# A decoder block on eight cores: the own block's k and v, the carry products and the scan's input products in another order, and those products on 64 rows each

## The edit

On TensorE k and v of the own block and all carry products come ahead of gate 0, and the first input product directly behind them. Gates 0 and 1 follow it, and gates 2 and 3 both stand ahead of the turns. VectorE's list is arranged to match: own k before the third carry product, low pieces of q in two halves, one piece of g ahead of the first scan and three behind it. SBUF slots 2 and 5 change places for the two branch weights and for the two last expert query weights. Each input product of 128 rows by 512 columns becomes two of 64 rows by 256 columns, on rows 0 to 63 and 64 to 127, into a bank each that holds the real and the imaginary part; the masked input `um` and the scan's products are laid out for that.

```diff
-SLOT = [0, 1, 2, 3, 6, 3, 5, 4, 2, 0, 1, 3, 5, 2, 4, 0, 1, 3, 5, 2]
+SLOT = [0, 1, 2, 3, 6, 3, 5, 4, 2, 0, 1, 3, 2, 5, 4, 0, 1, 3, 2, 5]
...
 PE_STEPS
-    ("uturn",), ("state", 6), ("gate", 0), ("gm", 2), ("gm", 3), ("gm", 4), ("k", 7), ("v", 7), ("gm", 5), ("gate", 1), ("gm", 6), ("gm", 7),
-    ("bu", 0), ("q", 7), ("bu", 1), ("gate", 2), ("qkturn", 1), ("qkturn", 0), ("ascore", 0), ("ascore", 1), ("score",), ("gate", 3), ("g", 7),
+    ("uturn",), ("state", 6), ("k", 7), ("gm", 2), ("gm", 3), ("gm", 4), ("v", 7), ("gm", 5), ("gm", 6), ("gm", 7), ("bu", 0), ("gate", 0),
+    ("gate", 1), ("q", 7), ("bu", 1), ("gate", 2), ("gate", 3), ("qkturn", 1), ("qkturn", 0), ("ascore", 0), ("ascore", 1), ("score",), ("g", 7),
...
 DVE_STEPS
-    ("gm", 0), ("gm", 1), *low("q", 0, 4), ("gm", 2), ("gm", 3), ("gm", 4), ("k", 7), ("gm", 5), *low("g", 0, 3), ("gm", 6), ("gm", 7),
-    ("carry",), *low("g", 3, 4), ("scan", 0), ("q", 7), ("scan", 1), ("unturn", 1), ("ascore", 0), ("ascore", 1), ("score",), *low(("gate", 4), 0, 1),
+    ("gm", 0), ("gm", 1), *low("q", 0, 2), ("k", 7), ("gm", 2), ("gm", 3), ("gm", 4), *low("q", 2, 4), ("gm", 5), ("gm", 6), ("gm", 7),
+    ("carry",), *low("g", 0, 1), ("scan", 0), *low("g", 1, 4), ("q", 7), ("scan", 1), ("unturn", 1), ("ascore", 0), ("ascore", 1), ("score",), *low(("gate", 4), 0, 1),
...
 ACT_STEPS
-    ("u", 7), ("gate", 0), ("v", 7), ("state", 6), ("gate", 1), ("gate", 2), ("qkturn", 1), ("qkturn", 0), ("ascore", 0),
-    ("ascore", 1), ("gate", 3), ("anorm", 0), ("anorm", 1), ("g", 7),
+    ("u", 7), ("v", 7), ("gate", 0), ("state", 6), ("gate", 1), ("gate", 2), ("gate", 3), ("qkturn", 1), ("qkturn", 0), ("ascore", 0),
+    ("ascore", 1), ("anorm", 0), ("anorm", 1), ("g", 7),
...
-BUF_SLOT = (4, 0, 1, 3, 5, 2)
+BUF_SLOT = (4, 0, 1, 3, 2, 5)
...
-    um = at("nh", 4096, "um", [P, 2, 4, P])
+    um = at("nh", 4096, "um", [P, 2, 2, P])
...
 bu on TensorE
+                both = [free((k, ct, half)) for half in range(2)]
                 for c in range(2):
-                    part = (k, ct, c)
-                    pe.matmul(free(part), bbar_t[:, c, ct, :], um[:, ct, :, :].rearrange("p a b -> p (a b)"),
-                              start=True, stop=True).then_inc(misc_full, 1)
+                    for half in range(2):
+                        rows = slice(P // 2 * half, P // 2 * (half + 1))
+                        mm = pe.matmul(both[half][:, SW * c:SW * (c + 1)], bbar_t[rows, c, ct, :], um[rows, ct, :, :].rearrange("p a b -> p (a b)"),
+                                       start=True, stop=True)
+                        if c:
+                            mm.then_inc(misc_full, 1)
...
 uturn on VectorE
-                    tt(um[:, ct, :, :], bank(s)[:, ct * P:(ct + 1) * P].unsqueeze(1).to_broadcast([P, 4, P]), group, ALU.mult)
+                    tt(um[:, ct, :, :], bank(s)[:, ct * P:(ct + 1) * P].unsqueeze(1).to_broadcast([P, 2, P]), group, ALU.mult)
...
 scan on VectorE
-                tt(prod[0][:, :], bank(re), c, ALU.mult)
-                out_done(re, tt(prod[3][:, :], bank(re), sn, ALU.mult))
-                tt(prod[1][:, :], bank(im), sn, ALU.mult)
-                out_done(im, tt(prod[2][:, :], bank(im), c, ALU.mult))
-                read_out(dve, im)
-                tt(prod[0][:, :], prod[0][:, :], prod[1][:, :], ALU.add)
-                link(tt(prod[2][:, :], prod[2][:, :], prod[3][:, :], ALU.subtract))
+                for half in range(2):
...
+                    tt(by_cos[:, half, :, :], src, table[0], ALU.mult)
+                    out_done(part, tt(by_sin[:, half, :, :], src, table[1], ALU.mult))
+                read_out(dve, part)
+                turned_back = by_cos[:, :, 0, :], by_cos[:, :, 1, :]
+                tt(turned_back[0], turned_back[0], by_sin[:, :, 1, :], ALU.add)
+                link(tt(turned_back[1], turned_back[1], by_sin[:, :, 0, :], ALU.subtract))
```

More of the change, by code:

```diff
@@ L68, in constant_columns @@
     widths = (("g_mix", KD), ("g_mem", KD), ("g_ffn", KD), ("a_re", ST), ("a_im", ST), ("log_dt", ST),
-              ("kfac", HB * RH), ("qfac", RH), ("inv", 64), ("power", HB), ("group", 4), ("pair", 2), ("d", 2),
+              ("kfac", HB * RH), ("qfac", RH), ("inv", 64), ("power", HB), ("group", 2), ("pair", 2), ("d", 2),
               ("ident", P), ("decay", RH * P), ("iota", P), ("iota50", NCAND), ("b", 2 * ST * GW), ("c", 2 * ST * GW), ("b_near", 2 * ST * GN))
@@ L96, in shape_constants @@
              "power": row([P * (HB - 1 - b) + 1 for b in range(HB)]),
-             "group": (np.arange(P)[:, None] // 32 == np.arange(4)[None, :]), "pair": (np.arange(P)[:, None] // 64 == np.arange(2)[None, :])}
+             "group": (np.arange(P)[:, None] // 32 % 2 == np.arange(2)[None, :]), "pair": (np.arange(P)[:, None] // 64 == np.arange(2)[None, :])}
     return {n: a.astype(np.float32) for n, a in parts.items()}
@@ L174 @@
     ("v", 4), ("mv",), ("u", 3), ("u", 4), ("lturn", 0), ("lturn", 1), ("lturn", 2), ("lturn", 3), ("v", 5), ("u", 5), ("v", 6), ("u", 6),
-    ("u", 7), ("gate", 0), ("v", 7), ("state", 6), ("gate", 1), ("gate", 2), ("qkturn", 1), ("qkturn", 0), ("ascore", 0),
-    ("ascore", 1), ("gate", 3), ("anorm", 0), ("anorm", 1), ("g", 7), ("aturn", 0), ("aturn", 1), ("mix",), ("gate", 4), ("y",), ("gate", 5), ("glu",), ("gturn", 0), ("gturn", 1),
+    ("u", 7), ("v", 7), ("gate", 0), ("state", 6), ("gate", 1), ("gate", 2), ("gate", 3), ("qkturn", 1), ("qkturn", 0), ("ascore", 0),
+    ("ascore", 1), ("anorm", 0), ("anorm", 1), ("g", 7), ("aturn", 0), ("aturn", 1), ("mix",), ("gate", 4), ("y",), ("gate", 5), ("glu",), ("gturn", 0), ("gturn", 1),
     ("hnorm",), ("wq", 0), ("wq", 1), ("score2", 1), ("wq", 2), ("score2", 2), ("wq", 3), ("score2", 3), ("sel", 0), ("xe",),
@@ L383, in build_program @@
     prod = [at("m", 2048 * i, f"prod{i}", [P, HALF]) for i in range(4)]
+    prod_of = [at("m", 4096 * i, f"prod_of{i}", [P, 2, 2, SW]) for i in range(2)]
     psc = at("m", 0, "psc", [P, MH, MEM])
@@ L1421, in _ @@
                 dve.wait_ge(sq_done, NORM_NO[HB - 2])
-                group = col("group").unsqueeze(2).to_broadcast([P, 4, P])
+                group = col("group").unsqueeze(2).to_broadcast([P, 2, P])
                 for ct in range(2):
-                    tt(um[:, ct, :, :], bank(s)[:, ct * P:(ct + 1) * P].unsqueeze(1).to_broadcast([P, 4, P]), group, ALU.mult)
+                    tt(um[:, ct, :, :], bank(s)[:, ct * P:(ct + 1) * P].unsqueeze(1).to_broadcast([P, 2, P]), group, ALU.mult)
                 for ct in range(2):
@@ L1450, in _ @@
                 ct = s[1]
-                c, sn = (etab[:, i, 4 * ct:4 * ct + 4, :].rearrange("p a b -> p (a b)") for i in range(2))
-                re, im = ("bu", ct, 0), ("bu", ct, 1)
-                by_pe(dve, im)
-                tt(prod[0][:, :], bank(re), c, ALU.mult)
-                out_done(re, tt(prod[3][:, :], bank(re), sn, ALU.mult))
-                tt(prod[1][:, :], bank(im), sn, ALU.mult)
-                out_done(im, tt(prod[2][:, :], bank(im), c, ALU.mult))
-                read_out(dve, im)
-                tt(prod[0][:, :], prod[0][:, :], prod[1][:, :], ALU.add)
-                link(tt(prod[2][:, :], prod[2][:, :], prod[3][:, :], ALU.subtract))
-                for i, pr in enumerate((prod[0], prod[2])):
-                    start = pr[:, :].rearrange("p (a t) -> p a t", a=4)[:, :, 0:1]
-                    last = tt(start, start, carry[:, i, 4 * ct:4 * ct + 4].unsqueeze(2), ALU.add)
+                by_cos, by_sin = prod_of[0], prod_of[1]
+                for half in range(2):
+                    part = ("bu", ct, half)
+                    by_pe(dve, part)
+                    src = bank(part).rearrange("p (c n) -> p c n", c=2)
+                    table = [etab[:, i, 4 * ct + 2 * half:4 * ct + 2 * half + 2, :].rearrange("p a b -> p (a b)").unsqueeze(1).to_broadcast([P, 2, SW])
+                             for i in range(2)]
+                    tt(by_cos[:, half, :, :], src, table[0], ALU.mult)
[4 more added lines that the diff above has]
+                link(tt(turned_back[1], turned_back[1], by_sin[:, :, 0, :], ALU.subtract))
+                for i, pr in enumerate(turned_back):
+                    start = pr.rearrange("p h (a t) -> p h a t", a=2)[:, :, :, 0:1]
+                    last = tt(start, start, carry[:, i, 4 * ct:4 * ct + 4].rearrange("p (h a) -> p h a", h=2).unsqueeze(3), ALU.add)
                 link(last)
-                for i, pr in enumerate((prod[0], prod[2])):
+                for i, pr in enumerate(turned_back):
                     for a in range(4):
@@ L1468, in _ @@
                         last = dve.tensor_tensor_scan(ws[:, ct, i, cols], small[:, S_MAG, 4 * ct + a:4 * ct + a + 1].to_broadcast([P, P]),
-                                                      pr[:, cols], 0.0, ALU.mult, ALU.add)
+                                                      pr[:, a // 2, P * (a % 2):P * (a % 2) + P], 0.0, ALU.mult, ALU.add)
```

## The computation

```python
z = n @ w_in                      # q, k, v, g, S5 inputs, memory queries, 3 x 1024 gates
ret = retention(rope(q_r), rope(k_r), v_r); ret = rms(ret) * silu(g_r)
bu = einsum("bsgh,gph->bsgp", u, bb)            # S5: 16 groups of 16 inputs and 64 states
x  = associative_scan(lam, bu)                   # complex, over the sequence
ssm = glu(gelu(Re(C x) + D u))
mattn = memory_attention(q_m, k_m, v_m)          # 4 heads, 256 memory tokens
h += (sig(g_R)*(ret @ W_R) + sig(g_S)*(ssm @ W_S) + sig(g_M)*(mattn @ W_M)) @ w_out
h += peer(rms_norm(h))                           # 8 heads x 16 experts gathered per token
```

## The kernel as it stood

| | |
|---|---|
| time, median of 3 runs | 658.13 us (657.14 to 658.58) |
| the profiled execution | 655.83 us, span 653.9 us on its slowest core |
| spans of the eight cores | 650.0 to 653.9 us |
| busy over the span | TensorE 79%, VectorE 69%, ScalarE 25%, GpSimd 25% |
| 120 to 140 us | TensorE 20.00 of 20 us, VectorE 15.60 |
| 140 to 158 us | TensorE 18.00 of 18 us, VectorE 11.49 |
| 158 to 166 us | TensorE 8.00 of 8 us, VectorE 7.58 |
| 166 to 190 us | TensorE 22.46 of 24 us, VectorE 23.73 |
| 190 to 212 us | TensorE 21.40 of 22 us, VectorE 21.09 |
| 212 to 235 us | TensorE 20.03 of 23 us, VectorE 20.83 |
| 235 to 282 us | expert queries and the first selection |
| 282 to 654 us | expert rows gathered, DMA engines busy 96% |

### Its profile

The page is one execution under the profiler, slowest core; times in us unless marked ns, Lnnn a source line. Parts: engine busy times, 40 slices in busy tenths (PEclk is TensorE's granted clock), DMA queues, the critical chain, the costliest instruction groups (busy, mean ns, idle before and its releaser), DMA issues.

```text
span 653.9 us, 6496 instructions; the slowest of 8 cores (650.0 to 653.9 us)
## 1 busy us (share of the span) xinstructions
PE 516.4 (79%) x2046; PEld 260.4 (40%) x2046; DVE 453.4 (69%) x1175; ACT 163.7 (25%) x379; POOL 162.6 (25%) x179
## 2 busy tenths in 40 slices
PE   3999999999999898877848649659559549768665
PEld 0474586454454378633323213224224214223221
DVE  3969989786999966297594594494495494395345
ACT  3865742001142012321120120121121121021112
POOL 0025100000500013252525225224324323323300
PEclk9999999999999999997989878778878877778899
DMA  8995377319599939999999999999999999999993
GB/s 226 324 323 195 129 260 274 101 75 290 189 313 357 304 134 311 332 339 348 341 344 319 336 346 341 341 333 335 343 342 344 336 325 349 341 333 348 328 343 145
DMA packets 34594, 191.90 MB, mean 293 GB/s; under 512 B 3968, under 2 KB 4224, under 8 KB 17280
## 3 DMA queue, kind: packets, MB, share of 16 engines
q0 software_dynamic: 18432, 134.23, 60.0%
q1 hardware_dynamic: 15696, 56.66, 26.0%
q10 hardware_dynamic: 432, 0.61, 0.4%
HBM read 190.95 MB, written 0.52 MB: 293 GB/s over the span
## 4 chain that ended last, share of the span: by engine, by line
PE 39%; DVE 23%; DMA 23%; issue 10%; ACT 3%; POOL 1%; SPq 0%; POOLq 0%; DVEq 0%; ACTq 0%
DMA rows<-in_experts,idx 22%; PE main L961 10%; PE main L918 7%; PE main L919 7%; PE main L920 7%; PE main L1158 4%; DVE junk L1642 3%; DVE wf L1278 2%; DMA x_turned<-in_x_turned 1%; DVE match L1628 1%; DVE match L1629 1%; DVE chosen L1630 1%; DVE ws L1468 1%; PE misc L1174 1%; PE state_ps L1015 1%
## 5 line engine op out<-in xcount | busy, mean ns | idle before, releaser
L961 PE MATMUL main<-rows,diag 128*128 128x512 f32 x508 | 263.8, 682 | 107.9 <-ACT diag L725 107.9
L1642 DVE CUSTOM_DVE_ANT_0 junk<-rows,x_expert 128x1024 f32<-128x1024 f32 x128 | 154.1, 1225 | 122.6 <-DMA rows<-in_experts,idx 122.2
L961 PEld LDWEIGHTS main<-rows,diag 128*128 128x128 f32 x508 | 109.2, 220 | 262.6 <-issue 131.9
L698 POOL DMA_INDIRECT rows<-in_experts,idx x128 | 134.4, 1050 | 251.3 <-PE main L961 205.7
L918 PE MATMUL main<-w,x_turned 128*128 128x512 bf16 (+1 forms) x192 | 68.0, 354 | 12.8 <-DVE w L1274 9.8
L919 PE MATMUL main<-w,x_turned 128*128 128x512 bf16 (+1 forms) x192 | 68.0, 354 | 0.0
L920 PE MATMUL main<-w,x_turned 128*128 128x512 bf16 (+1 forms) x192 | 67.8, 353 | 0.0
L892 ACT ACTIVATE gel<-hid 128x4 f32<-128x4 f32 (+2 forms) x37 | 7.6, 205 | 235.4 <-DVE hid L1642 235.4
L1278 DVE TENSOR_TENSOR wf<-wf 128x1024 bf16<-128x1024 f32 x44 | 56.7, 1377 | 0.2
L725 ACT ACTIVATE diag<-con,fac 128x128 f32<-128x128 f32 x127 | 41.1, 391 | 8.2 <-DVE fac L1232 8.2
L642 POOL TENSOR_SCALAR stat<-stat 128x1 f32<-128x1 f32 (+2 forms) x11 | 5.7, 519 | 119.9 <-ACT x_rows L744 54.4
(11 more groups left out here) (365 smaller groups left out, 599.9 us busy)
## 6 DMA issues: line engine op xcount, KB each, us to landing
wf<-in_weights SPq DMA_DIRECT2D x44, 512.0 KB, 8.7
wf<-in_weights SPq DMA_DIRECT2D x4, 2048.0 KB, 10.9
stage<-in_weights SPq DMA_DIRECT2D x20, 256.0 KB, 9.9
x_turned<-in_x_turned SPq DMA_DIRECT2D x8, 512.0 KB, 8.5
x_rows<-in_x_rows SPq DMA_DIRECT2D x8, 512.0 KB, 9.9
more_stage<-in_weights SPq DMA_DIRECT2D x12, 256.0 KB, 9.9
apart<-in_weights SPq DMA_DIRECT2D x4, 512.0 KB, 5.9
rows<-in_experts,idx POOLq DMA_INDIRECT x128, 21.9
```

Of the source, the lines that this page charges most:

```text
L698: pool.indirect_dma_start(buf[n % NBUF][:, :], None, ins["experts"], bass.IndirectOffsetOnAxis(idx[:, n:n + 1], 0)).then_inc(got[n % NBUF] ...
L961: mm = pe.matmul(sum_ps[j][:, :], diag[:, n % 8, :], buf[n % NBUF][:, D + j * HALF:D + (j + 1) * HALF], start=False, stop=n == LAST - 1)
L1642: dve.tensor_tensor_reduce(junk[:, n % 2, :], buf[n % NBUF][:, 0:D], xe[:, :], 1.0, 0.0, ALU.mult, ALU.add, hid[:, n:n + 1]).then_inc(dott ...
```

## Forecast, written ahead of the run

TensorE and VectorE were taken to share the limit from the first input product to the mixer's end, TensorE alone before; -2.6 + 1.7 and about 0.3 from a shorter wait gave -1.2 us: 656.8 us, range 654.6 to 658.9.

## Timing with the edit

The kernel needs nearly the same time, 0.27% less.

The changed kernel took 655.46 us (median of 14 runs) against 657.55 us for the kernel before (14 runs). The ratio leaves out one execution of the changed kernel that took 694.98 us, with granted clocks of 0.80 to 0.83 on four cores where the other cores had 0.90 to 0.91. It is 0.9973, with a 95% interval of 0.9961 to 0.9985: faster by 1.8 us, between 1.0 and 2.6, a small change but clear of the noise.

The account below looks back on a forecast made before the run.

Parts of the forecast that it names:

- shorter products save TensorE time because two of 64 rows run side by side: Input products on TensorE: pairs took 1.98 and 1.88 us; side by side each saves about 0.8, 1.5 us in all.
- TensorE would idle ahead of the first input product, about 1.7 us: VectorE reads the second to last carry product near 149 us; the first input product needs that bank, no gate hiding it.
- The smaller mask: Masked input on VectorE: a 256-column write for a 512-column one, mostly vanishing in VectorE's wait for k.
- two waits at the turns of q and k and at the memory scores, 1.07 us, go: TensorE's waits of 0.59 and 0.48 us on VectorE's scan go, as two gates now precede the turns.
- the wait ahead of the transposes of the attention weights shrinks by 0.3 us: Before the turns of the attention weights: a shorter wait, gaining about 0.3 us.
- VectorE's lead is lost: VectorE's scan starts about 9 us earlier, then waits for q, memory scores and, near 191 us, the retention mix.
- the gain is passed on in full: Behind 235 us everything hangs on what came before, so a gain there passes on in full.
- GpSimd would slow the pieces of g: GpSimd's slowing of VectorE moves onto the pieces of g, inside VectorE's slack; no size given.

## Afterwards

### Why the prediction was right, and where its terms were off

The main cause of the measured 1.8 us: TensorE's work between the transposes of u and the retention mix takes 1.78 us less (57.06 to 55.28 us, all eight cores alike), and nothing behind it moves. The new order makes 1.24 us of that, since with the order alone the stretch took 55.82 us and the kernel 656.15 us against 656.88. The 64-row products make the other 0.54 us, and only in the new order: alone in the old one they left the stretch at 57.07 us and the kernel at 656.66 us against 656.88.

The forecast was a gain of 1.2 us and 656.8 us, with a range of 654.6 to 658.9; the kernel took 655.46 us. Point by point:

- **That shorter products save TensorE time because two of 64 rows run side by side.** Right: a pair gave way to the next matmul after 1.07 us instead of 1.82 and 1.71, together 1.39 us, where 1.5 was forecast. The Trainium skill, "TensorE: Matmul & The Clock Gate", under "Why this matters for your kernels", has small-K matmuls in distinct row groups run concurrently; the trace agrees, with 1.07 us for four products where 128-row pairs held 1.82 and 1.71. No run had the four 64-row products one behind another, so that they overlap is read from the times alone.
- **That TensorE would idle ahead of the first input product, about 1.7 us.** Right in kind, 1.44 us in size. The forecast had the right bank, that of the second to last carry product, and the right moment: near 149 us, and VectorE had read it at 149.12. But it charged the wait to the new order, and only the 64-row form needs that bank before its first product, as it writes two banks at once. With the new order and 128-row products the wait was 0.60 us; made to wait for both banks, the same kernel idled 1.62 us and its stretch grew from 55.82 to 56.75 us. The first pair's saving of 0.75 us is therefore all spent on the longer wait (1.44 against 0.60). The smaller mask was forecast to vanish mostly in a wait of VectorE: with both banks waited for, the wait was 1.62 us with the large mask and 1.44 with the small one, so 0.18 us of it showed. The Trainium skill, "TensorEngine Tiling (Array Packing)", under "Gotcha 1: PSUM Pressure", says that different row tiles write to different PSUM banks; the 1.02 us between 0.60 and 1.62 is the price of that here.
- **That two waits at the turns of q and k and at the memory scores, 1.07 us, go.** Half right. From the first transposes of q and k to the next big projection it was 4.35 us before and 3.54 after, so 0.81 us: the wait at the turns went, but 0.44 us remains ahead of the memory scores. The profile names no releaser for it. Both banks of the scores must be free, and one holds the turned k, which ScalarE copies out behind the sigmoid of gate 3:
```profile
179.41 1.08 ACT L718 ACTIVATE qk_t<-misc 128x512 f32<-128x512 f32 x2
```
  The first of these two copies ended near 180.0 us and the scores started at 180.10, which fits; no run tested it.
- **That the wait ahead of the transposes of the attention weights shrinks by 0.3 us.** This is the term that was most under-sized: from the last matmul of g to the retention mix it was 2.01 us before (187.72 to 189.73) and 1.10 after (187.35 to 188.45), a gain of 0.91 us. VectorE reduces the memory scores at 181.23 us instead of 184.23, so ScalarE's exponentials and scaling end at 186.2 us, ahead of the transposes at 187.58; before, they ended at 189.2, inside the transposes that began at 188.44. The forecast took the wait of 0.33 us that the timeline shows ahead of the group and overlooked 0.42 us of waiting inside it (1.29 against 0.87 us); the shown idle time also starts only at the modelled end of the matmul before, which hides another 0.16.
- **That VectorE's lead is lost.** Right: it had the carry 9.9 us sooner and then idled 4.47, 0.37, 0.34 and 1.54 us.
- **That the gain is passed on in full.** Right: 46.08 and 46.12 us from the mix to the first expert query, 37.46 us both times from there to the first weighted sum. With gate 0 moved ahead of the first input product the wait of 1.44 us was gone, the stretch was 1.41 us shorter still, and the kernel took 653.39 us against 656.88.
- **That GpSimd would slow the pieces of g.** Wrong, at no cost: see the last section.

The sum, from the traces: -1.39 for the products, -0.81 and -0.91 for the two places behind, +1.44 for the wait, is -1.67 us. Of the remaining 0.11, the carry products make 0.08: in two groups instead of three they took 2.66 us instead of 2.74. The forecast of -1.2 us was short by the 0.6 us at the attention weights. Its two misses of 0.26 us each, at the waits that were to go and at the wait that was to come, cancelled, which is luck.

The forecast as a whole held; its division between the order and the products did not. By its terms the order alone would have cost about 0.3 us (-1.07 - 0.3 + 1.7) and the products would have given 1.5 in any order. Measured, the order alone gave 1.24 us and the products alone nothing.

The exchange of SBUF slots played no part: with it undone the stretch was 55.27 us and the ratio 0.9971 against 0.9973.

### What to carry to other kernels

- Two savings on one path need not add. On a path that two engines share, a shorter step on one engine is worth nothing while the other has no idle time (with the 64-row products alone 57.07 us against 57.06), and its price shows only once the order has taken the other engine off the path.
- Small products packed side by side write several banks at once, and this kernel starts them only when all of these are free. Ahead of such a pack put long work that needs none of them: moving one projection of 5.4 us there was worth 1.41 us of stretch, beside 1.78 for the whole change.
- Where executions differ by more than the change, read it between two landmarks on one engine over all cores: the stretch agreed within 0.06 us over the cores where spans differed by 7.9.

### What the hardware showed that was not expected

VectorE and GpSimd hinder each other in both directions. In the kernel before, GpSimd's three products of the scan (1.28, 1.28 and 1.47 us) held up VectorE's rotation of q, whose two 256-column operations took 1.53 and 1.50 us where the same ones for the own k took 0.42 each:
```profile
169.65 1.53 DVE L1411 TENSOR_TENSOR qkr<-rot,rot 128x256 f32<-128x256 f32 x1
171.10 1.50 DVE L1412 TENSOR_TENSOR qkr<-rot,rot 128x256 f32<-128x256 f32 x1
```
In the changed kernel VectorE's three low pieces come first and it is GpSimd that stands. Timeline of GpSimd in the changed kernel:
```profile
158.52 4.92 POOL L676 TENSOR_TENSOR scan_tmp<-ws,etab 128x512 f32<-128x512 f32 x1 [75.41 <-DVE ws L1476]
163.40 1.28 POOL L677 TENSOR_TENSOR scan_tmp<-ws,etab 128x512 f32<-128x512 f32 x1
```
The first took 4.92 us against 1.28 for the next like it, and it ended about when VectorE's pieces and itself together would have (3.87 + 1.28 us after 158.5). The pieces took 3.87 us for three, 1.29 each, as elsewhere (5.12 us for the four pieces of q in the kernel before). The Trainium skill, "SBUF — State Buffer", under "Who interferes with whom", has VectorE instructions with two SBUF inputs and GpSimd's reads contend, and the order of issue decide who blocks; these two cases agree with it, 1.50 us for 0.42 on one side and 4.92 for 1.28 on the other. GpSimd had time to spare: its half of the turning back was done at 169.9 us, long before `y` read it at 197.32. VectorE was not spared altogether: GpSimd, held up, was still at work when VectorE rotated q, and the same two operations took 0.66 and 1.50 us there. VectorE had just idled for 4.47 us, so TensorE lost nothing by it.
